# Three output tiles side by side in place of two as the first products behind a layer norm

## The chip, the core and the metric

One Trainium2 chip, one core of it. The metric is the device time of one execution in microseconds; of several runs the median is given. Times in the trace count from the start of the profiled execution's span.

## What is computed

Two residual blocks follow each other on a sequence of 512 tokens of width 1024. The first has two layers (`DEPTH = 2`), each a mixer, a layer norm, a squared-ReLU MLP and a layer norm:

```python
for layer in range(DEPTH):
    if layer % 2 == 0:
        h = _rwkv_moba_mixer(x, ...)
    else:
        h = _dilated_mixer(x, c_w_in[j], c_w_out[j], pos)
    x = _layer_norm(DEEPNORM_ALPHA * x + h, ln1_g[layer], ln1_b[layer])
    x = _layer_norm(DEEPNORM_ALPHA * x + _sq_relu_mlp(x, mlp_w1[layer], mlp_w2[layer]),
                    ln2_g[layer], ln2_b[layer])

def _layer_norm(x, g, b):
    mu = jnp.mean(xf, -1, keepdims=True)
    var = jnp.mean(jnp.square(xf - mu), -1, keepdims=True)
    return ((xf - mu) * lax.rsqrt(var + LN_EPS) * g + b).astype(x.dtype)
```

The second block, again of two layers, begins each layer with an RMS norm, and its mixer joins differential attention, retention, a short convolution and gates. Everything is in float32.

## The kernel before, in words

**Layout and products.** The activations lie transposed: `xT` holds 8 slices (`DT`) of 128 features by 512 tokens. Every projection is a row of output tiles of 128 features by 512 tokens, one PSUM bank each. An output tile needs one unit of weights (128 by 1024), and per slice three matmuls, because both factors are split into a high and a low half: high by high, high by low, low by high. So a tile is 24 matmuls of 512 columns (`product`, lines 340 to 342).

**Weights.** SyncE loads them into a ring of three slots of two units (`fill`). For each unit ScalarE writes the high half (`split_hi`, line 313) and VectorE subtracts it to get the low half (`split_lo`, line 321). There are `AHEAD = 3` buffers for split units; unit n goes to buffer n % 3, so the split of unit n + 3 waits on `unit_used` until the last matmul of unit n is done. `product` waits on `lo_ready` for its unit.

**The order of the work.** Nothing is planned at run time: each stage is a list of (work, tick) pairs, and every engine runs its own function of each pair in that order (`emit`). A wait in an engine's list holds up all that stands behind it on that engine.

**Behind a layer norm.** `layer_norm` gives its output slice by slice: VectorE centres and scales a slice (lines 898, 919), ScalarE writes the high half of the result (936) and the result itself (938), VectorE the low half (926). At four places the first products of the next projection run while this goes on, in `two_products`: slice by slice, with output tiles 0 and 1 side by side (lines 358 and 359 for the high half of the slice, 362 for the low half). Tile 2 follows as an ordinary product, then tile 3 and so on. The four places:

- A, from 416.94 us: `squared_relu` (first half of the MLP, layer 0). Behind each tile, ScalarE applies ReLU (1761), then splits a weight unit (313), then writes a high half (1764); VectorE squares (1769), splits (321), writes a low half (1772). Eight banks rotate.
- B, from 786.33 us: `project` of the dilated mixer, 40 tiles in three banks. ScalarE copies a tile out (644) and splits (313); VectorE splits (321) and then applies the rotary embedding to four tiles of five (676 to 680), with the bank as scratch. Tile t waits for the rotary steps of tile t - 3.
- C, from 1167.35 us: as A, layer 1.
- D, from 1537.49 us: `project` of the second block, layer 0. There a layer norm and an RMS norm follow each other; the products take the layer norm's output times a gain, and each tile is multiplied by the RMS factor as it is copied out by VectorE (667). The mean of squares is summed on TensorE between the slices (983, passed as `between`); ScalarE takes its root (959), VectorE the reciprocal (968). TensorE's list then holds the mean of squares of the first head (1873, needs tile 0 squared by ScalarE, 1863), tile 2, the mean for the second head (1873), tile 3.

The splits of units 3, 4, ... stand in ScalarE's and VectorE's lists behind the copies of tiles 0, 1, ...

Of the kernel before, what the change touches and what calls it, by code (L numbers as in the profile page):

```python
# [208 lines left out]
class Core:  # L209
# [136 lines left out]
            if part is None or end in part:  # L346
                last.then_inc(self.unit_used, 1)

    def two_products(self, pe, outs, n, rhs, hi_ready, lo_ready, between=None):


        pe.wait_ge(self.lo_ready, n + 2)
        for i in range(DT):
            w = slice(i * P, (i + 1) * P)
            pe.wait_ge(hi_ready, i + 1)
            for u, out in zip((n, n + 1), outs):
                hi, lo = self.w_hi[:, u % AHEAD, w], self.w_lo[:, u % AHEAD, w]
                pe.matmul(out, hi, rhs.hi(i), start=(i == 0), stop=False)  # L358
                pe.matmul(out, lo, rhs.hi(i), start=False, stop=False)
            pe.wait_ge(lo_ready, i + 1)  # L360
            for u, out in zip((n, n + 1), outs):
                last = pe.matmul(out, self.w_hi[:, u % AHEAD, w], rhs.lo(i), start=False, stop=(i == DT - 1))  # L362
                if i == DT - 1:
                    last.then_inc(self.unit_used, 1)
            if between is not None:
                between(pe, i)
# [232 lines left out]
def project(k, first, src, rhs, out, turned=(), cos="cos", sin="sin", rows=64, banks=(0, 1, 2), free=None,  # L599
            rhs_ready=None, factor=None, arrived=None, bank_free=None, between=None, two=None):  # L600

    src_hi, src_lo, copied, chain, roped = (k.sem() for _ in range(5))
    if src:
        rhs_ready = src_lo  # L610
    order = [t for t in range(len(out)) if t in turned]
    n_out, nb = len(out), len(banks)

    def tensor(pe, t):
        if two is not None and t == 0:
            k.two_products(pe, [k.bank(b) for b in banks[0:2]], first, rhs, two, rhs_ready, between)
        elif two is not None and t == 1:
            return
        elif t < n_out:
            if t - nb in order:  # L620
                pe.wait_ge(roped, order.index(t - nb) + 1)
            elif t >= nb:
                pe.wait_ge(copied, t - nb + 1)
            elif bank_free is not None:
                bank_free(pe, t)
            k.product(pe, k.bank(banks[t % nb]), first + t, rhs, rhs_ready=rhs_ready if t == 0 else None,
                      between=between if t == 0 else None)

    def scalar(act, t):
        if t == 0 and src:  # L630
            for n, v in enumerate(src):
                act.wait_ge(arrived[n], 16)
                act.activation(rhs.hi(n), v, ACT.Copy).then_inc(src_hi, 1)
                if n == 0:
                    k.split_hi(act, 0)
            for n in range(1, AHEAD):
                k.split_hi(act, n)
        if 1 <= t <= n_out:
            o = t - 1
            if free is not None:  # L640
                free(act, o)
            if factor is None:
                act.wait_ge(k.unit_used, first + t)
                act.activation(out[o], k.bank(banks[o % nb]), ACT.Copy).then_inc(copied, 1)
            k.split_hi(act, first + o + AHEAD)

    chains = []

    def vector(dve, t):
        if t == 0:  # L650
            chains.append(Chain(dve, chain))
            if src:
                for n, v in enumerate(src):
                    dve.wait_ge(src_hi, n + 1)
                    dve.tensor_tensor(rhs.lo(n), v, rhs.hi(n).bitcast(F32), ALU.subtract).then_inc(src_lo, 1)
                    if n == 0:
                        k.split_lo(dve, 0)
                for n in range(1, AHEAD):
                    k.split_lo(dve, n)
                dve.wait_ge(k.vec_loaded, 16)  # L660
                dve.tensor_scalar(k.vec[:, 0:HALVED], k.vec[:, 0:HALVED], 0.5, None, ALU.mult).then_inc(k.halved, 1)
                dve.wait_ge(k.halved, 1)
        ch = chains[0]
        if 1 <= t <= n_out:
            if factor is not None:
                dve.wait_ge(k.unit_used, first + t)
                dve.tensor_tensor(out[t - 1], k.bank(banks[(t - 1) % nb]), factor, ALU.mult).then_inc(copied, 1)
            k.split_lo(dve, first + t - 1 + AHEAD)
        if t - 1 in order:
            bank, o, c, si = k.bank(banks[(t - 1) % nb]), out[t - 1], k.c(cos), k.c(sin)  # L670
            dve.wait_ge(copied, t)
            if arrived is not None:
                dve.wait_ge(k.first_loaded, 16)
            for r in range(0, rows, 64):
                a, b = slice(r, r + 32), slice(r + 32, r + 64)
                ch(dve.tensor_tensor(bank[a], o[b], si[b], ALU.mult))
                ch(dve.tensor_tensor(bank[b], o[a], si[a], ALU.mult))
            ch.sync()
            ch.then(dve.tensor_tensor(o[0:rows], o[0:rows], c[0:rows], ALU.mult))
            dve.tensor_tensor(o[0:rows], o[0:rows], bank[0:rows], ALU.add).then_inc(roped, 1)  # L680

    w = Work(n_out + 1, tensor, scalar, vector, end=first + n_out)
    w.copied, w.roped = copied, roped
    return w
# [1052 lines left out]
def squared_relu(k, first, rhs, out, hi_ready=None, rhs_ready=None, free=None):  # L1737

    relu_done, squared, out_hi, out_lo = (k.sem() for _ in range(4))
    buf = [k.tile(0), k.tile(1)]

    def tensor(pe, t):
        if t == 0 and rhs_ready is not None:
            k.two_products(pe, [k.bank(0), k.bank(1)], first, rhs, hi_ready, rhs_ready)
        elif t == 1 and rhs_ready is not None:
            return
        elif t < MLP_HALF:
            if t >= 8:  # L1750
                pe.wait_ge(relu_done, t - 7)
            elif free is not None:
                free(pe, t)
            k.product(pe, k.bank(t % 8), first + t, rhs)

    def scalar(act, t):
        if t < MLP_HALF:
            act.wait_ge(k.unit_used, first + t + 1)
            if t >= 2:
                act.wait_ge(out_lo, t - 1)  # L1760
            act.activation(buf[t % 2], k.bank(t % 8), ACT.Relu).then_inc(relu_done, 1)  # L1761
            k.split_hi(act, first + t + AHEAD)
            act.wait_ge(squared, t + 1)
            act.activation(out.hi(t), buf[t % 2], ACT.Copy).then_inc(out_hi, 1)

    def vector(dve, t):
        if t < MLP_HALF:
            dve.wait_ge(relu_done, t + 1)
            dve.tensor_tensor(buf[t % 2], buf[t % 2], buf[t % 2], ALU.mult).then_inc(squared, 1)  # L1769
            k.split_lo(dve, first + t + AHEAD)  # L1770
            dve.wait_ge(out_hi, t + 1)
            dve.tensor_tensor(out.lo(t), buf[t % 2], out.hi(t).bitcast(F32), ALU.subtract).then_inc(out_lo, 1)

    w = Work(MLP_HALF, tensor, scalar, vector, end=first + MLP_HALF)
    w.relu_done, w.out_lo = relu_done, out_lo
    return w
# [874 lines left out]
```

## Time and profile before

| | us |
|---|---|
| median of 3 runs | 3162.48 (3156.83 to 3165.34) |
| the profiled execution | 3163.89 |
| its span, first to last instruction | 3162.1 |
| TensorE busy | 3074.4 |
| VectorE busy | 1774.3 |
| ScalarE busy | 1163.9 |
| mean granted TensorE clock | 0.986 |

Busy time of TensorE comes from modelled ends of its matmuls; how densely they run is better read from the distance of their starts. Those starts, and what the other engines do meanwhile, are in the timeline; the granted clock of a stretch and the busy time in it are in the table by stretches.

### The profile page before, as it was taken

The page shows a single profiled execution, that of the slowest core. Times are in us where ns is not written, and L with a number is a line of the kernel's source. Part 1 is how long each engine was busy: PE and PEld are TensorE (multiplying, and loading weights), DVE is VectorE, ACT ScalarE, POOL GpSimd, SP SyncE. Part 2 cuts the span into 40 slices and gives each one's busy share as a digit, 9 for nine tenths or more (in the row PEclk, how much of TensorE's full clock was granted, in tenths as well). Part 3 has the DMA queues.
Part 4 walks back from the last instruction along what each step waited for, and adds up shares of the span by engine and source line. Part 5 has one row for each costly group of instructions (what it writes and reads, how often), then busy time and mean ns, then how long its engine had stood idle before and what let it go on. Part 6 is the DMA issues. An engine that isn't in the chain of part 4 may idle for free.

```text
span 3162.1 us, 40571 instructions
## 1 busy us (share of the span) xinstructions
PE 3074.4 (97%) x16544; PEld 2424.7 (77%) x16544; DVE 1774.3 (56%) x2718; ACT 1163.9 (37%) x1833; POOL 179.1 (6%) x129
## 2 busy tenths in 40 slices
PE   8988899999999899999899999999999999999999
PEld 6777678887777678887677688788877768878887
DVE  3765453344777764243577545654647755566463
ACT  4443242232444443132453423432335442343232
POOL 1211010002000020001100000000010000000000
PEclk9999899999999999999999999999999999999999
DMA  4210022222111112222222122223232112222322
GB/s 171 80 55 20 28 80 93 94 94 102 67 67 67 67 54 100 98 96 93 90 75 73 67 93 94 94 80 114 79 116 80 67 67 93 93 94 81 112 84 77
DMA packets 41556, 264.77 MB, mean 84 GB/s; under 512 B 4600, under 2 KB 4984, under 8 KB 13980
## 3 DMA queue, kind: packets, MB, share of 16 engines
q1 hardware_dynamic: 41364, 262.18, 24.2%
q8 instruction: 131, 2.15, 0.3%
q14 instruction: 53, 0.43, 0.0%
q10 hardware_dynamic: 8, 0.01, 0.0%
HBM read 260.07 MB, written 3.42 MB: 83 GB/s over the span
## 4 chain that ended last, share of the span: by engine, by line
PE 80%; DVE 5%; ACT 2%; issue 1%; DVEq 0%; ACTq 0%
PE psum L340 24%; PE psum L341 24%; PE psum L342 24%; PE psum L1042 1%; DVE tiles L1106 1%; PE psum L2116 1%; PE psum L2117 1%; PE psum L2115 1%; ACT tiles L1082 1%; PE psum L1051 1%; DVE w_lo L321 1%; PE psum L1033 1%; PE psum L362 1%; PE psum L358 1%; PE psum L692 0%
## 5 line engine op out<-in xcount | busy, mean ns | idle before, releaser
L340 PE MATMUL psum<-hi,w_hi 128*128 128x512 f32 x3608 | 1447.0, 401 | 16.4 <-DVE w_lo L321 8.6
L341 PE MATMUL psum<-lo,w_hi 128*128 128x512 f32 x3608 | 1427.9, 396 | 0.0
L342 PE MATMUL psum<-hi,w_lo 128*128 128x512 f32 x3608 | 1427.4, 396 | 0.0
L321 DVE TENSOR_TENSOR w_lo<-ring,w_hi 128x1024 fp32r<-128x1024 f32 (+1 forms) x495 | 593.4, 1200 | 427.4 <-ACT w_hi L313 427.2
L313 ACT ACTIVATE w_hi<-ring 128x1024 fp32r<-128x1024 f32 (+1 forms) x495 | 505.4, 1021 | 889.3 <-PE psum L342 826.2
L340 PEld LDWEIGHTS psum<-hi,w_hi 128*128 128x128 f32 x3608 | 678.6, 188 | 188.1 <-DVE lo L592 8.9
L341 PEld LDWEIGHTS psum<-lo,w_hi 128*128 128x128 f32 x3608 | 678.4, 188 | 168.3 <-issue 7.0
L342 PEld LDWEIGHTS psum<-hi,w_lo 128*128 128x128 f32 x3608 | 678.1, 188 | 166.0
L781 DVE SCALAR_TENSOR_TENSOR xT<-xT,psum 128x512 f32<-128x512 f32 x96 | 65.9, 687 | 211.2 <-PE psum L342 211.2
L1082 ACT ACTIVATE tiles<-tiles,small 128x256 f32<-128x256 f32 (+3 forms) x176 | 94.9, 540 | 146.2 <-DVE small L1106 145.8
L1769 DVE TENSOR_TENSOR tiles<-tiles 128x512 f32<-128x512 f32 x64 | 44.3, 693 | 169.8 <-ACT tiles L1761 169.8
L1761 ACT ACTIVATE tiles<-psum 128x512 f32<-128x512 f32 x64 | 38.3, 599 | 212.1 <-PE psum L342 209.3
L1069 ACT ACTIVATE tiles<-psum 128x128 f32<-128x128 f32 (+1 forms) x80 | 35.0, 438 | 180.9 <-PE psum L1033 180.9
L2145 DVE TENSOR_TENSOR psum<-psum,tiles 128x512 f32<-128x512 f32 x48 | 33.6, 700 | 116.1 <-PE psum L342 116.0
L1042 PE MATMUL psum<-tiles 128*128 128x256 f32 (+7 forms) x352 | 90.7, 441 | 0.0
L797 POOL TENSOR_TENSOR tiles<-tiles 128x512 f32<-128x512 f32 x18 | 31.3, 1739 | 830.8 <-ACT tiles L756 830.8
L1051 PEld LDWEIGHTS psum<-tiles 128*128 128x128 f32 x400 | 54.9, 196 | 22.4 <-ACT tiles L1069 18.0
L1800 ACT ACTIVATE tiles<-psum,vec 128x512 f32<-128x512 f32 x44 | 34.2, 778 | 99.1 <-DVE psum L1813 99.1
L1807 ACT ACTIVATE hi<-tiles 128x512 fp32r<-128x512 f32 x44 | 27.8, 632 | 113.0 <-DVE tiles L1828 113.0
L1051 PE MATMUL psum<-tiles 128*128 128x128 f32 x400 | 62.7, 289 | 2.5 <-ACT tiles L1073 2.5
L826 POOL TENSOR_TENSOR tiles<-xT 128x512 f32<-128x512 f32 x4 | 6.1, 1526 | 1026.8 <-DVE xT L781 1026.8
L1042 PEld LDWEIGHTS psum<-tiles 128*128 128x128 f32 (+1 forms) x352 | 46.9, 192 | 21.4 <-issue 15.6
(262 smaller groups left out, 2630.4 us busy)
## 6 DMA issues: line engine op xcount, KB each, us to landing
ring<-in_weights SPq DMA_DIRECT2D x211, 1024.0 KB, 4.8
ring<-in_weights SPq DMA_DIRECT2D x28, 704.0 KB, 4.0
ring<-in_weights SPq DMA_DIRECT2D x4, 896.0 KB, 4.5
ring<-in_weights SPq DMA_DIRECT2D x3, 832.0 KB, 4.3
xT<-in_x SPq DMA_DIRECT2D x8, 256.0 KB, 5.7
tiles<-bias_repeated SPq DMA_DIRECT2D x8, 256.0 KB, 6.7
out<-xT SPq DMA_DIRECT2D x8, 256.0 KB, 2.8
held<-in_const SPq DMA_DIRECT2D x1, 1344.0 KB, 7.9
```

The costliest lines, as they stand in the source:

```text
L313: act.activation(self.w_hi[:, n % AHEAD, 0:UNITS[n] * P], self.raw(n), ACT.Copy).then_inc(self.hi_ready, 1)
L321: dve.tensor_tensor(self.w_lo[:, n % AHEAD, w], self.raw(n), self.w_hi[:, n % AHEAD, w].bitcast(F32), ALU.subtract).then_inc(self.lo_ready, 1)
L340: pe.matmul(out, hi, rhs.hi(first + at), start=(at == 0), stop=False)
L341: pe.matmul(out, hi, rhs.lo(first + at), start=False, stop=False)
L342: last = pe.matmul(out, lo, rhs.hi(first + at), start=False, stop=(at == end))
L781: dve.scalar_tensor_tensor(out=k.x(t), in0=k.x(t), scalar=scale, in1=k.bank(t % nb), op0=ALU.mult, op1=ALU.add).then_inc(added, 1)
L1042: pe.matmul(s_bank[g][:, lo:hi], q[:, i * P:(i + 1) * P], key[:, lo:hi], start=True, stop=True).then_inc(scores_done, 1)
L1051: last = pe.matmul(o_bank[:, i * P:(i + 1) * P], heads[h][1][:, b], probT[u % 2][:, b], start=(j == 0), stop=(j == i))
L1069: act.activation(probT[(u + 1) % 2][:, 0:(i + 1) * P], t_bank[:, 0:(i + 1) * P], ACT.Copy).then_inc(turned_copied, 1)
L1082: act.activation(prob[g][:, lo:hi], prob[g][:, lo:hi], ACT.Exp, bias=s[:, top:top + 1], scale=-1.0, accum_out=s[:, 3 + g:4 + g]).then_inc( ...
L1761: act.activation(buf[t % 2], k.bank(t % 8), ACT.Relu).then_inc(relu_done, 1)
L1769: dve.tensor_tensor(buf[t % 2], buf[t % 2], buf[t % 2], ALU.mult).then_inc(squared, 1)
```

## The change

`two_products` becomes `first_products`, which takes any number of output banks; both callers pass three banks, and tile 2 is no longer a product of its own. The wait at the start asks for as many split units as there are banks. In each slice the high-half matmuls of all three tiles are issued, then the wait for the slice's low half, then the three low-half matmuls. The number of matmuls is the same, and nothing else is edited.

```diff
-    def two_products(self, pe, outs, n, rhs, hi_ready, lo_ready, between=None):
+    def first_products(self, pe, outs, n, rhs, hi_ready, lo_ready, between=None):
-        pe.wait_ge(self.lo_ready, n + 2)
+        pe.wait_ge(self.lo_ready, n + len(outs))
         for i in range(DT):
             w = slice(i * P, (i + 1) * P)
             pe.wait_ge(hi_ready, i + 1)
-            for u, out in zip((n, n + 1), outs):
+            for u, out in zip(range(n, n + len(outs)), outs):
                 hi, lo = self.w_hi[:, u % AHEAD, w], self.w_lo[:, u % AHEAD, w]
                 pe.matmul(out, hi, rhs.hi(i), start=(i == 0), stop=False)
                 pe.matmul(out, lo, rhs.hi(i), start=False, stop=False)
             pe.wait_ge(lo_ready, i + 1)
-            for u, out in zip((n, n + 1), outs):
+            for u, out in zip(range(n, n + len(outs)), outs):
                 last = pe.matmul(out, self.w_hi[:, u % AHEAD, w], rhs.lo(i), start=False, stop=(i == DT - 1))
                 if i == DT - 1:
                     last.then_inc(self.unit_used, 1)
@@ project
         if two is not None and t == 0:
-            k.two_products(pe, [k.bank(b) for b in banks[0:2]], first, rhs, two, rhs_ready, between)
-        elif two is not None and t == 1:
+            k.first_products(pe, [k.bank(b) for b in banks[0:3]], first, rhs, two, rhs_ready, between)
+        elif two is not None and t in (1, 2):
             return
@@ squared_relu
         if t == 0 and rhs_ready is not None:
-            k.two_products(pe, [k.bank(0), k.bank(1)], first, rhs, hi_ready, rhs_ready)
-        elif t == 1 and rhs_ready is not None:
+            k.first_products(pe, [k.bank(0), k.bank(1), k.bank(2)], first, rhs, hi_ready, rhs_ready)
+        elif t in (1, 2) and rhs_ready is not None:
             return
```

## Rows read from the trace of the kernel before

**Rows 1.** The page, its parts 1 (busy time) and 4 (chain that ended last).

```profile
PE 3074.4 (97%) x16544; PEld 2424.7 (77%) x16544; DVE 1774.3 (56%) x2718; ACT 1163.9 (37%) x1833; POOL 179.1 (6%) x129
...
PE 80%; DVE 5%; ACT 2%; issue 1%; DVEq 0%; ACTq 0%
```

**Rows 2.** Timeline of TensorE at A: start, duration (us), engine, line, operation.

```profile
416.94 0.76 PE L358 MATMUL psum<-hi,w_hi 128*128 128x512 f32 x1 [2.19 <-ACT hi L936]
417.50 0.63 PE L359 MATMUL psum<-hi,w_lo 128*128 128x512 f32 x1
...
420.06 0.41 PE L359 MATMUL psum<-hi,w_lo 128*128 128x512 f32 x1
...
430.25 0.40 PE L340 MATMUL psum<-hi,w_hi 128*128 128x512 f32 x1
...
435.85 0.40 PE L340 MATMUL psum<-hi,w_hi 128*128 128x512 f32 x1
```

**Rows 3.** Timeline of ScalarE and VectorE at A; brackets: idle before, what ended it.

```profile
410.28 1.22 DVE L321 TENSOR_TENSOR w_lo<-ring,w_hi 128x1024 fp32r<-128x1024 f32 x1 [0.39 <-ACT w_hi L313]
...
430.22 0.60 ACT L1761 ACTIVATE tiles<-psum 128x512 f32<-128x512 f32 x1 [1.38 <-PE psum L362]
430.71 1.05 ACT L313 ACTIVATE w_hi<-ring 128x1024 fp32r<-128x1024 f32 x1
...
431.80 1.23 DVE L321 TENSOR_TENSOR w_lo<-ring,w_hi 128x1024 fp32r<-128x1024 f32 x1 [0.25 <-ACT w_hi L313]
```

**Rows 4.** Timeline at B: TensorE, ScalarE's copy of tile 0, VectorE's last rotary step.

```profile
786.33 0.77 PE L358 MATMUL psum<-hi,w_hi 128*128 128x512 f32 x1 [2.21 <-ACT hi L936]
...
792.30 0.40 PE L358 MATMUL psum<-hi,w_hi 128*128 128x512 f32 x1
...
799.77 0.63 PE L362 MATMUL psum<-lo,w_hi 128*128 128x512 f32 x2
800.20 0.60 ACT L644 ACTIVATE tiles<-psum 128x512 f32<-128x512 f32 x1 [1.97 <-PE psum L362]
800.24 0.39 PE L340 MATMUL psum<-hi,w_hi 128*128 128x512 f32 x1
...
805.20 0.68 DVE L680 TENSOR_TENSOR tiles<-tiles,psum 64x512 f32<-64x512 f32 x1
...
805.93 0.50 PE L340 MATMUL psum<-hi,w_hi 128*128 128x512 f32 x1
```

**Rows 5.** Timeline of TensorE at C.

```profile
1171.18 0.39 PE L359 MATMUL psum<-hi,w_lo 128*128 128x512 f32 x1
...
1180.68 0.39 PE L340 MATMUL psum<-hi,w_hi 128*128 128x512 f32 x1
```

**Rows 6.** D: stretch (length; PE, PEld, DVE, ACT, POOL busy; clock, DMA, GB/s), then timeline.

```profile
1543.06:1558.50 15.44, 15.44 (x55) 9.95 (x53) 5.59 (x9) 9.10 (x15) 1.92 (x4) 1.00 0.00 1
...
1557.48 1.02 PE L983 MATMUL psum<-tiles,common 128*128 128x512 f32 x2
...
1563.37 0.63 ACT L1863 ACTIVATE tiles<-tiles 128x512 f32<-128x512 f32 x1 [3.20 <-DVE tiles L667]
...
1564.05 2.07 PE L1873 MATMUL psum<-tiles,common 128*128 128x512 f32 x2 [5.55 <-ACT tiles L1863]
1565.14 1.42 PE L340 MATMUL psum<-hi,w_hi 128*128 128x512 f32 x1
...
1566.75 0.62 ACT L1863 ACTIVATE tiles<-tiles 128x512 f32<-128x512 f32 x1
...
1572.44 0.79 PE L340 MATMUL psum<-hi,w_hi 128*128 128x512 f32 x1
```

**Rows 7.** Stretches behind two idle times; TensorE's one wait between 850 and 853 us.

```profile
1563.54:1566.95 3.41, 2.90 (x5) 1.67 (x6) 3.27 (x7) 2.19 (x4) 0.00 (x0) 0.50 0.00 0
...
852.13:865.00 12.87, 12.87 (x56) 9.94 (x57) 10.23 (x20) 5.37 (x11) 0.00 (x0) 1.00 0.07 11
...
PE psum L1033 <- DVE tiles L1126: 1.6, 1, 1.6
```

## The prediction

> **What bounds the kernel now.** I read the page first: TensorE is busy 97% of the span, and the chain of work that ended last lies 80% on TensorE [rows 1]. So a microsecond in which TensorE doesn't stream is, nearly everywhere, a microsecond of the end. Then I read the timeline of the four places that the diff touches, which I call A (first half of the first MLP, from 416.94 us), B (projection of the dilated mixer, from 786.33), C (first half of the second MLP, from 1167.35) and D (projection of the second block, layer 0, from 1537.49). In each the reader is to see three things: how densely the matmuls start while the layer norm still delivers its eight slices, what happens on ScalarE and VectorE as the first output tile is complete, and when TensorE starts the fourth tile (t = 3). That last moment is my yardstick: by then both kernels have done the same 72 matmuls, and from there on the code is the same.
>
> At A the matmuls start 0.427 us apart from 417.50 to 420.06, when the clock is at its 1.2 GHz level, and 0.2333 us apart later (24 of them between 430.25 and 435.85, 2.4 GHz) [rows 2]. Seven had started before 420.06; of the 48 of the side-by-side phase 41 were left, worth 41 x 0.2333 = 9.57 us, and they took 430.25 - 420.06 = 10.19. So TensorE loses 0.62 us at A to waits for the norm. By the same count C loses 9.50 - 39 x 0.2333 = 0.40 us between 1171.18 and 1180.68 [rows 5], and B nothing: 34 matmuls in the 7.94 us from 792.30 to 800.24, and 34 x 0.2333 = 7.93 [rows 4]. At D TensorE is busy 15.44 of 15.44 us from the rise of the clock to the last mean [rows 6]; then it stands idle 5.55 us for the squares of the first head, which need the norm's factor, which needs the last mean.
>
> **What the change removes.** Half as many matmuls again per slice: nine instead of six, 2.10 us instead of 1.40. The waits for the norm go: 0.62 at A, 0.40 at C, 0 at B. No instruction is added or taken away. The added wait at the start, for a third split weight unit, costs nothing: that unit's lo half is finished at 410.28 + 1.22 = 411.50, five microseconds before the first product [rows 3], and it is alike at the other three. Bank 2 has been read long before.
>
> **What it adds: the fourth unit isn't split.** There are three buffers for split weights. ScalarE may overwrite one when `unit_used` says that its unit is done, and VectorE's subtraction follows; t = 3 waits for both. Before, two buffers came free at 430.2 and the third tile's 5.60 us of matmuls covered the copy, the split and, at B, the rotary steps. After, all three tiles end together and nothing is left to cover them. Until then ScalarE and VectorE have nothing else queued, so the wait is the bare chain.
>
> A: at 420.06 seven of 72 have started, 65 x 0.2333 = 15.17, so the 72nd slot ends at 435.23. The first tile's last matmul starts three slots earlier, at 434.53. Relu starts 0.43 after it (B's copy started at 800.20, after a last matmul at 799.77 that met no wait [rows 4]), so at 434.96. The split starts 0.49 later (430.22 to 430.71), the subtraction 1.09 after that (430.71 to 431.80) and takes 1.23 [rows 3]: 437.77, and t = 3 starts at 437.85 against 435.85. **A: +2.0 us.** The further splits follow at about 2.3 us each, well inside 5.6 us per tile.
>
> C: 63 slots from 1171.18 end at 1185.88; the same chain gives 1188.5 against 1180.68 + 5.60 = 1186.28 [rows 5]. **C: +2.2.**
>
> B: the fourth tile reuses bank 0 and so waits for the rotary steps of the first tile, which VectorE does after the split. Gapless, 58 slots from 792.30 end at 805.83; the copy starts at 805.83 - 0.70 + 0.43 = 805.56, which is 5.36 later than the 800.20 of before. The whole chain behind it (split, subtraction, rotary steps to the end of the last at 805.20 + 0.68 = 805.88) keeps its length, and t = 3, which started at 805.93 the moment that the steps were done [rows 4], starts at 811.29. **B: +5.4.**
>
> D: TensorE has no slack in the ramp, so 24 more matmuls put off the last mean by 24 x 0.2333 = 5.6 us: 1557.48 becomes 1563.08. The chain to the first head's square and mean moves with it (1563.37 and 1564.05 become 1568.97 and 1569.65) [rows 6]. Before, the third tile then ran, and the second head's mean came behind it. After, the second head's mean follows at once in TensorE's order and waits for its square, which ends at 1566.75 + 0.62 + 5.6 = 1572.97; t = 3 starts 1.09 behind it (1564.05 to 1565.14, at the lower clock), at 1574.06 against 1572.44. **D: +1.6.** Queued behind that waiting mean is all of TensorE's work. So the third tile fills no idle time at D; it only moves it.
>
> **The clock.** After the idle 5.55 us at D the granted clock was 0.50 from 1563.54 to 1566.95, 2.9 us beyond the restart; after an idle 1.6 us at 850.5 it stayed at 1.00 [rows 7]. At the lower level a matmul takes 0.427 instead of 0.2333, so each such microsecond loses 0.45. B's new idle time (805.9 to 811.3) is as long as D's: 2.9 x 0.45 = 1.3 us. D restarts twice; from 1574.06 to 2.9 us behind 1573.0 it loses 0.8. At A and C TensorE idles 2.6 us, between the two rows: bounds are 0 and 2.9 x 0.45 = 1.3 each, and as 2.6 is a little nearer to 1.6 I let one of the two fall: 1.3. Together 3.4. [...]
>
> **Sum.** 2.0 + 2.2 + 5.4 + 1.6 = 11.2 of bare waits, 3.4 of clock: +14.6 us. The profiled execution took 3163.89 (span 3162.1), 1.4 above the median of 3162.48; so 3178.5 on its own scale and 3177.1 on the median's, which I forecast: **3177 us**. Nothing behind the four places looks able to give it back: TensorE streams without a gap over 1 us to the next norm at A and C; behind B VectorE is late by the same amount, and the 1.6 us gap at 850.5 could swallow at most itself.
>
> **Rivals.** (1) *The clock falls everywhere.* A and C 1.3 each; B and D stay low as long as the slowest of the four ramps did, at B itself, where the first 14 matmuls took 5.97 us (786.33 to 792.30 [rows 4]), 0.426 each: 6.0 x 0.45 = 2.7, and 4.9 x 0.45 = 2.2. 11.2 + 2.6 + 4.9 = 18.7, so 3181. For it: idle times of 2.6 us are long beside the 1.6. (2) *The clock holds* at A and C, B and D pay half of their 2.1, and the gap at 850.5 swallows 1.6: 11.2 + 1.0 - 1.6 = 10.6, so 3173. For it: the row of 850.5. (3) *The other side: the third tile at D really fills the idle time.* Place: the ramp at D. If TensorE has 0.70 us free in each of the eight slices, the last mean doesn't move, and t = 3 starts at 1574.06 - 5.6 = 1568.5, 4.0 before 1572.44 instead of 1.6 behind. Sum 14.6 - 5.6 = 9.0, within 0.3%, 3171.5. It decides at 5.1 us of slack over the eight slices; the row shows none, though matmul ends are modelled, and that is what speaks for it. (4) *Only the waits go.* If the fourth unit were split in time after all (it would take a free fourth buffer), A and C would gain 0.6 and 0.4 and D up to 5.55: -6.6, 3155.9. The Trainium skill (Perfetto Trace Analysis, section "Optimization Strategy") tells one to find the gaps on the contended engine and to interleave regimes, which is this reading of the change. Against it: ScalarE's split before waited for TensorE's last use of the buffer, and three buffers are three. That the change doesn't do what it says I rule out: weights and banks are ready in time.
>
> **How the numbers follow.** About 0.3% (9.5 us) is what a measurement of this kernel can tell from no change. Forecast, 11 to 17 us: 0.46. Rival 1, 17 to 20: 0.19. Rival 2, 8 to 11: 0.21, a third of it below 9.5. Rival 3: 0.11, two thirds below 9.5. Rival 4: 0.03, and below -9.5 only by scatter. Slower 0.82, same 0.16, faster 0.02. Range: the low end is rival 2 less 1.3 us (the clock rose 3.1 us after the first matmul at A and 6.0 at B, 2.9 x 0.45 = 1.3, which the changed kernel may meet otherwise) and less some 2.5 of the runs' scatter (3156.83 to 3165.34): 3169. The high end is rival 1 with as much: 3185.
>
> **What would show it.** In the changed kernel's trace TensorE should wait at A and C some 2.6 us for the split's subtraction, at B 5.5 us for the last rotary step, at D again about 5.5 us for the first head's square and 1 to 2 us for the second's; the ramps should stream nine matmuls a slice with no wait for the norm, and the last mean at D should come 5.6 us later. I am wrong if a wait at A or C is under 1 us (a cover that I overlooked), if D's mean keeps its place, or if the tail of a stage gives the time back.

## The result: slower by 0.41%

| | median, us | runs |
|---|---|---|
| before | 3160.44 | 6 (3156.83 to 3165.34) |
| three tiles side by side | 3172.88 | 6 (3170.74 to 3174.42) |
| ratio | 1.0041 | 95% interval 1.0031 to 1.0050 |

The profiled execution of the changed kernel took 3172.63 us, its span is 3170.8. I forecast 3177 (3169 to 3185) and slower by over 0.3%. In the longer comparisons of the experiments below, where the kernel before ran 27 and 22 times, its median was 3159.2 and 3160.08: its profiled execution, 3163.89, on which the prediction rests, lies 4 to 5 us above them.

The page of the changed kernel has as many instructions and nearly the same busy times. What it has more of is idle time of TensorE ahead of line 340, ended by the low half of the weights. This is the line of the page's part 5 for it, of the kernel before and then of the changed one (busy time and mean ns, idle time before and what ended most of it; the 32 matmuls fewer are those of tile 2, which now stand in lines 358 to 362):

```profile
L340 PE MATMUL psum<-hi,w_hi 128*128 128x512 f32 x3608 | 1447.0, 401 | 16.4 <-DVE w_lo L321 8.6
L340 PE MATMUL psum<-hi,w_hi 128*128 128x512 f32 x3576 | 1435.4, 401 | 26.3 <-DVE w_lo L321 13.2
```

The changed kernel's wait in the list of waits (total, times, longest):

```profile
PE psum L340 <- DVE w_lo L321: 13.2, 3, 8.3
```

One of the three waits is that of 8.3 us at the kernel's start, which the kernel before has too (8.6 us there); the other two are A's and C's, 2.42 us each. Here is A in the timeline (start, duration, engine, line; in brackets the idle time before and what ended it), which answers to [rows 2] and [rows 3]:

```profile
428.68 0.86 PE L362 MATMUL psum<-lo,w_hi 128*128 128x512 f32 x3
429.11 0.60 ACT L1761 ACTIVATE tiles<-psum 128x512 f32<-128x512 f32 x1 [6.67 <-PE psum L362]
429.61 1.05 ACT L313 ACTIVATE w_hi<-ring 128x1024 fp32r<-128x1024 f32 x1
430.69 1.22 DVE L321 TENSOR_TENSOR w_lo<-ring,w_hi 128x1024 fp32r<-128x1024 f32 x1 [0.26 <-ACT w_hi L313]
431.97 0.79 PE L340 MATMUL psum<-hi,w_hi 128*128 128x512 f32 x1 [2.42 <-DVE w_lo L321]
```

The first of the three last matmuls (from 428.68) completes the first tile, and ReLU starts 0.43 us after it. ReLU and the high and low half of the fourth unit follow one another, and TensorE has nothing to do meanwhile. In the kernel before, the same ReLU, split and subtraction ran from 430.22 to 433.03 under the third tile's matmuls [rows 3]. B (answers to [rows 4]) and D (to [rows 6]):

```profile
801.51 0.86 PE L362 MATMUL psum<-lo,w_hi 128*128 128x512 f32 x3
801.94 0.60 ACT L644 ACTIVATE tiles<-psum 128x512 f32<-128x512 f32 x1 [6.00 <-PE psum L362]
806.93 0.68 DVE L680 TENSOR_TENSOR tiles<-tiles,psum 64x512 f32<-64x512 f32 x1
807.67 0.79 PE L340 MATMUL psum<-hi,w_hi 128*128 128x512 f32 x1 [5.30 <-DVE tiles L680]
...
1569.27 1.02 PE L983 MATMUL psum<-tiles,common 128*128 128x512 f32 x2
1575.85 2.07 PE L1873 MATMUL psum<-tiles,common 128*128 128x512 f32 x2 [5.55 <-ACT tiles L1863]
1579.22 2.08 PE L1873 MATMUL psum<-tiles,common 128*128 128x512 f32 x2 [1.30 <-ACT tiles L1863]
1580.31 1.42 PE L340 MATMUL psum<-hi,w_hi 128*128 128x512 f32 x1
```

At D the idle 5.55 us stands as it stood, only later, and a second one of 1.30 us has joined it. The last mean of squares (line 983) starts 24.21 us after the first matmul of the ramp, where it was 19.99.

**Where the time went, place by place.** The yardstick of the prediction, from the first side-by-side matmul to the first matmul of t = 3, needs one correction: how long the clock stays at its lower level in the ramp differs from one execution to the next, whether the ramp was changed or not: ramps with two tiles stayed there between 2.92 us (at B) and 6.43 us (at D) in the run of "A cover given back" below. These are the stretches up to the rise of the clock (length, busy times, then the granted clock, DMA, GB/s), of the kernel before and then of the changed one:

```profile
416.94:420.07 3.13, 3.13 (x8) 2.42 (x9) 3.13 (x7) 3.07 (x5) 0.00 (x0) 0.50 0.02 5
786.33:792.12 5.79, 5.79 (x14) 4.55 (x15) 5.79 (x11) 5.18 (x8) 0.00 (x0) 0.50 0.05 19
1167.35:1171.00 3.65, 3.65 (x9) 2.84 (x10) 3.65 (x7) 3.50 (x5) 0.00 (x0) 0.50 0.02 4
1537.49:1543.06 5.57, 5.57 (x11) 3.33 (x12) 5.57 (x11) 4.84 (x9) 0.00 (x0) 0.50 0.94 365
```

```profile
410.54:414.85 4.31, 4.31 (x10) 3.44 (x11) 4.31 (x9) 3.98 (x6) 0.00 (x0) 0.50 0.01 4
...
784.03:786.90 2.87, 2.87 (x7) 2.29 (x8) 2.87 (x6) 2.81 (x5) 0.00 (x0) 0.50 0.09 35
...
1170.06:1176.02 5.96, 5.96 (x14) 4.70 (x15) 5.96 (x11) 5.34 (x8) 0.00 (x0) 0.50 0.01 3
...
1545.06:1548.07 3.01, 3.01 (x7) 2.43 (x8) 3.01 (x6) 3.01 (x6) 0.00 (x0) 0.50 1.00 394
```

Each microsecond at the lower level loses 0.45 us (a matmul takes 0.427 there instead of 0.2333). The column "of it the ramp's clock" is what this makes of the difference between the two ramps, and the rest is what is left without it:

| place | t = 3, us after the ramp's start: before, after | difference | of it the ramp's clock | rest | forecast |
|---|---|---|---|---|---|
| A | 18.91, 21.43 | +2.52 | +0.53 | +1.99 | +2.0 |
| B | 19.60, 23.64 | +4.04 | -1.31 | +5.35 | +5.4 |
| C | 18.92, 22.16 | +3.24 | +1.04 | +2.20 | +2.2 |
| D | 34.95, 35.25 | +0.30 | -1.15 | +1.45 | +1.6 |

Behind t = 3 the granted clock was at its lower level once more, at all four places:

```profile
431.97:435.33 3.36, 3.36 (x8) 2.68 (x9) 3.36 (x5) 2.69 (x4) 0.00 (x0) 0.50 0.14 20
...
807.67:810.79 3.12, 3.12 (x7) 2.48 (x8) 3.02 (x4) 0.00 (x0) 0.00 (x0) 0.50 0.33 68
...
1192.22:1196.50 4.28, 4.28 (x12) 3.38 (x13) 4.28 (x6) 3.33 (x5) 0.00 (x0) 0.60 0.27 44
...
1575.85:1582.20 6.35, 5.05 (x7) 2.26 (x8) 6.17 (x8) 4.53 (x6) 0.00 (x0) 0.50 0.42 134
```

From t = 3 on these are 3.36, 3.12, 3.42 (a mean of 0.60 over 4.28 us means 0.80 of them at 0.50) and 1.89 us, together 11.8, worth 5.3 us. The stretches behind the four places did become longer by 1.58, 0.97, 1.63 and 0.88, together 5.06. So the four places cost 2.52 + 4.04 + 3.24 + 0.30 + 5.06 = 15.2 us between these two executions, and the spans differ by 8.7: the missing 6.4 lie ahead of A, where the code is the same and the changed kernel's execution arrived at 410.54 us and the other at 416.94. In the eight experiments below whose code ahead of A is also the same, A's ramp begins between 408.4 and 415.9 us. The medians, which average this, say 12.4, with an interval of 9.8 to 15.8.

### The profile page after: what moved, and what is told of

It reads as the page before. It is cut to its first block, busy times and chain, and to the rows that moved or that the text cites. A ratio compares the mean times of both kernels' runs of the same rounds, so it can differ in the third digit from the quotient of the medians.

```text
span 3170.8 us, 40571 instructions
## 1 busy us (share of the span) xinstructions
PE 3072.2 (97%) x16544; PEld 2423.7 (76%) x16544; DVE 1773.6 (56%) x2718; ACT 1163.6 (37%) x1833; POOL 179.7 (6%) x129
## 3 DMA queue, kind: packets, MB, share of 16 engines
HBM read 260.07 MB, written 3.42 MB: 83 GB/s over the span
## 4 chain that ended last, share of the span: by engine, by line
PE 80%; DVE 5%; ACT 2%; issue 1%; DVEq 0%; ACTq 0%
PE psum L340 23%; PE psum L341 23%; PE psum L342 23%; DVE tiles L1106 1%; PE psum L1042 1%; ACT tiles L1082 1%; PE psum L2117 1%; PE psum L2115 1%; PE psum L2116 1%; PE psum L358 1%; PE psum L1051 1%; PE psum L359 1%; DVE w_lo L321 1%; PE psum L362 1%; PE psum L1033 1%
## 5 line engine op out<-in xcount | busy, mean ns | idle before, releaser
L1761 ACT ACTIVATE tiles<-psum 128x512 f32<-128x512 f32 x64 | 38.2, 597 | 220.5 <-PE psum L342 206.4
L644 ACT ACTIVATE tiles<-psum 128x512 f32<-128x512 f32 x67 | 39.2, 585 | 65.1 <-PE psum L342 59.1
```

## The experiments

The first four were timed together on one chip and the next four on another, each time beside the kernel before; of the last two there is one time each, so their evidence is the trace. "Idle" is TensorE's, as the timeline of its matmuls has it.

**Each place alone.** `project` got an argument `wide`, the number of tiles side by side, and `squared_relu` went back to two banks where A and C were to keep two tiles:

```diff
-            k.first_products(pe, [k.bank(b) for b in banks[0:3]], ...)
-        elif two is not None and t in (1, 2):
+            k.first_products(pe, [k.bank(b) for b in banks[0:wide]], ...)
+        elif two is not None and 1 <= t < wide:
```

*Three at A and C.*

> Three tiles side by side at A and C alone, two at B and D. My theory (all three buffers of split weights come free together, so the fourth unit's split lies bare on the path, and the clock falls behind the idle time): TensorE idle about 2.4 us for the split's subtraction at A and at C, first matmul of t = 3 about 2.0 and 2.2 us later after the ramp's start than in the kernel before (the ramp's own clock adds up to 1.3 either way), then some 1.5 us lost to the lower clock at each place: in all +6 to +8 us on the median. Rival (B and D cost it all, A and C are hidden by the 5.6 us of the next tile): 0 to +1 us, and no idle time over 1 us at A and C.

Measured: 3167.15 us (before 3159.2), ratio 1.0025 (1.0014 to 1.0036), so +8.0. Idle 2.42 at A and 2.44 at C, both ended by line 321; t = 3 came 20.80 and 22.16 us after the ramp's start, which is 1.97 and 2.21 more than before once the ramp's clock is taken out. The rival falls. The clock fell behind C, and didn't behind A, though the idle time is the same:

```profile
434.05 0.50 PE L340 MATMUL psum<-hi,w_hi 128*128 128x512 f32 x1 [2.42 <-DVE w_lo L321]
```

The stretches behind t = 3 at A and C, with the granted clock third from the end:

```profile
434.05:437.50 3.45, 3.45 (x15) 2.82 (x16) 3.45 (x6) 2.71 (x4) 0.00 (x0) 1.00 0.12 19
1186.78:1191.03 4.25, 4.25 (x12) 3.36 (x13) 4.25 (x6) 3.33 (x5) 0.00 (x0) 0.60 0.27 50
```

*Three at B.*

> Three at B alone. My theory (the rotary steps of tile 0, which t = 3 waits for in its bank, have lost the 5.6 us of tile 2 that covered them): TensorE idle 5.3 us up to the last rotary step, t = 3 some 5.4 us later than before but for the ramp's clock, and 1 to 1.4 us of lower clock behind it: +5 to +7.5 us on the median. Rival (the dilated stage waits for VectorE later anyway, at the 1.6 and 8.0 us waits for the softmax, and swallows it): +2 or less, with those two waits shorter.

Measured: 3167.43, ratio 1.0029 (1.0019 to 1.0038), +8.2, above the upper end. Idle 5.29 up to the last rotary step; t = 3 came 4.32 later, 5.35 without the ramp's clock. The clock fell and rose again 3.5 us behind t = 3, worth 1.6. The later waits for the softmax are still 1.58 and 7.98 us (1.60 and 7.98 before), so the stage swallows nothing: the rival falls.

*Three at D.*

> Three at D alone. My theory (the last mean of squares comes 5.6 us later, as TensorE has no slack in the ramp, and tile 2 no longer lies between the means of the two first heads): last mean 5.6 us later after the ramp's start, idle 5.55 us unchanged, a second wait of 1.3 us at the second head's mean, t = 3 some 1.5 us later but for the ramp's clock, then 0.9 us of lower clock: +1 to +3 us on the median. Rival (tile 2 fills the idle 5.55 us): -4 us, with the last mean in its place.

Measured: 3163.22, ratio 1.0018 (1.0009 to 1.0026), +4.0, a microsecond above what I had put down. Idle 5.55 and 1.30; t = 3 came 0.38 later, 1.40 without the ramp's clock, and the last mean 4.31, which is 5.3 without it. The rival, a gain of 4 us with the mean in its place, falls.

Taken apart like this, the trace's terms are those of the changed kernel to within 0.05 us. The medians, 8.0 + 8.2 + 4.0 = 20, add up to more than its 12.4; the three intervals begin at 4.4, 6.0 and 2.8, together 13, and its own ends at 15.8. I take it for scatter, but it wasn't settled by more runs.

**A cover given back at A and C.** Three tiles at A and C and two at B and D; of the third tile the last four slices (`held`) are multiplied when the other two tiles are done:

```diff
+            beside = outs if i < DT - held else outs[:2]
...
+        for i in range(DT - held, DT) if len(outs) > 2 else ():
+            w, u = slice(i * P, (i + 1) * P), n + 2
+            pe.matmul(outs[2], hi, rhs.hi(i), start=False, stop=False)
+            pe.matmul(outs[2], lo, rhs.hi(i), start=False, stop=False)
+            last = pe.matmul(outs[2], hi, rhs.lo(i), start=False, stop=(i == DT - 1))
```

> As the first of these (three at A and C, two at B and D), but of tile 2 only slices 0 to 3 are multiplied beside the others; its 12 matmuls of slices 4 to 7 follow when tiles 0 and 1 are done (2.8 us). My theory: these 2.8 us cover the 2.4 us of ReLU, split and subtraction, so the idle time at A and C goes, the clock doesn't fall there, and t = 3 starts 0.4 to 0.6 us earlier than in the kernel before: -1 us on the median, 7 to 9 us below the first of these. Rival (matmuls of three tiles in turn, or the norm's own pace, cost the time, not the missing cover): as the first of these within 2 us, with the time lost inside the ramp.

Measured: 3158.87, ratio 0.9998 (0.9989 to 1.0006), 8.3 us below the first run. The idle time is gone, and the subtraction ends just as the held matmuls (lines 369 to 371) run out:

```profile
432.96 1.23 DVE L321 TENSOR_TENSOR w_lo<-ring,w_hi 128x1024 fp32r<-128x1024 f32 x1 [0.25 <-ACT w_hi L313]
...
433.98 0.40 PE L371 MATMUL psum<-lo,w_hi 128*128 128x512 f32 x1
434.24 0.50 PE L340 MATMUL psum<-hi,w_hi 128*128 128x512 f32 x1
```

t = 3 comes 18.31 us after the ramp's start at A, 0.60 earlier than before, and 19.01 at C (0.38 earlier without the ramp's clock); the clock fell behind neither. The missing cover is the cause at A and C, and the 0.4 to 0.6 us are all that side-by-side tiles had to win there.

**Work behind the mean at D.** Two tiles everywhere; in layer 0 of the second block the steps of the first two heads come one tile later:

```diff
-(heads, lambda u: 3 * (u // 2) + u % 2 + 1)
+(heads, lambda u: 3 * (u // 2) + u % 2 + 1 if u > 1 or l else u + 2)
```

> Two tiles at all four places, as before; at D the squares and means of the first two heads come one tile later in every engine's order, so that the ordinary product of tile 2 follows the last mean of squares at once. My theory (what TensorE idles for at D is the reciprocal's chain, and only work that stands behind the mean in its order can fill that): the idle 5.55 us shrinks to under 1 us, t = 3 starts some 7 us earlier after the ramp's start, the clock doesn't fall: -6 to -8 us on the median. Rival (the chain of the first heads is what the stage waits for, so that its delay comes back later): within 2 us of no change, with new waits in the attention behind it.

Measured: 3153.94 (before 3160.08), ratio 0.9980 (0.9971 to 0.9989), -6.1. Tile 2 follows the last mean without a gap, and t = 3 the first head's mean:

```profile
1531.52 0.77 PE L358 MATMUL psum<-hi,w_hi 128*128 128x512 f32 x1 [3.04 <-ACT hi L956]
...
1551.67 1.02 PE L983 MATMUL psum<-tiles,common 128*128 128x512 f32 x2
1552.12 0.79 PE L340 MATMUL psum<-hi,w_hi 128*128 128x512 f32 x1
...
1558.24 1.13 PE L1873 MATMUL psum<-tiles,common 128*128 128x512 f32 x2
1558.81 0.80 PE L340 MATMUL psum<-hi,w_hi 128*128 128x512 f32 x1
```

t = 3 starts 27.29 us after the ramp's start instead of 34.95. The rival, that the attention gives it back, falls: TensorE's idle times of over 0.9 us behind t = 3 are those of before (1.30 and 0.95 us, in each of the two layers). What follows t = 3 took 3.7 us longer in this execution for two other reasons: the second head's mean now stands there, and the clock fell once more at 2547.81, for 6.83 us (worth about 3), where the kernel before has the same idle times and no fall.

**Both.**

> Both at once: three tiles at A and C with the third held back for its last four slices, two at B, and at D the first heads' means one tile later. If the gains add up: 1 us at A and C and 7 at D, -7 to -9 us on the median. Rival (one eats the other's gain, or the scatter of the clock hides it): as the run with the heads later alone.

Measured: 3151.02, ratio 0.9970 (0.9958 to 0.9981), -9.1: the fastest of these kernels, at the far end of what I expected. It lies 2.9 us below the run with the heads later alone; its trace shows 0.58 us of this at A and 0.36 at C (the ramp's clock taken out), and the rest is not explained.

**A fourth buffer** (`AHEAD = 4`, and `RING = 2` to make room).

> Two tiles at all places, four buffers for split weights, and for lack of room two slots in the ring of raw weights in place of three: the control for the next one. Any theory: the products themselves are unchanged; within 5 us of the kernel before unless the shorter ring makes ScalarE's split wait for the load.

> Three tiles at all four places with four buffers (ring of two slots). My theory (at A and C the missing fourth buffer is the whole loss, at B the rotary steps in the first tile's bank, at D the late mean): against the two-tile kernel with four buffers, no idle time over 0.5 us behind the ramp at A and C and t = 3 there 0.4 to 0.6 us earlier; at B still idle about 5.3 us, at D still 5.55 and 1.3; in all 6 to 10 us above that kernel. Rival (the loss at A and C is ReLU and the banks, not the weights): idle 2.4 us at A and C as with three buffers, 12 to 16 us above that kernel.

Measured: 3163.69 for two tiles (ratio to before 1.0012, 1.0003 to 1.0021; ScalarE's longest wait for raw weights is 9.1 us instead of 2.5, so the shorter ring costs something) and 3175.32 for three (1.0046, 1.0034 to 1.0059). With four buffers the idle time at A and C is gone and B's is untouched; here A, then B, of the three-tile kernel:

```profile
436.23 0.86 PE L362 MATMUL psum<-lo,w_hi 128*128 128x512 f32 x3
436.93 0.39 PE L340 MATMUL psum<-hi,w_hi 128*128 128x512 f32 x1
...
804.95 0.86 PE L362 MATMUL psum<-lo,w_hi 128*128 128x512 f32 x3
811.11 0.80 PE L340 MATMUL psum<-hi,w_hi 128*128 128x512 f32 x1 [5.30 <-DVE tiles L680]
```

So it is the weights' buffers at A and C, not ReLU or banks, and something else at B. The medians differ by 11.6, more than the 6 to 10 expected and near the rival's 12 to 16, so it is the idle times that decide. Counted from the start of A's ramp the two traces differ by 8.3 (B 4.70, 1.42 behind it, D 1.23, 1.62 behind it, the rest -0.6). That t = 3 comes 0.4 to 0.6 earlier at A and C I could not see: A came 0.66 earlier and C 0.07, which is no more than the ramps' clock gave them (it rose 1.48 and 0.12 us earlier).

**Part of the cover at B, and no cover at D.** The third tile at B held back like at A and C above; and three tiles at D with the first heads' steps two tiles later (`u + 3`).

> Three tiles at B alone (two at A, C and D), of which the third is held back for its last four slices: 12 matmuls, 2.8 us, run when tiles 0 and 1 are done. My theory (at B the cover is missing from the copy to the last rotary step of tile 0, 5.3 us): the idle time shrinks by those 2.8 us, to about 2.5, and still ends with the last rotary step. Rival (a fixed cost of the third tile in its bank): idle 5.3 as without the holding back, or none at all.

> Three tiles at D alone, and the first two heads' means behind tiles 3 and 4 in every engine's order, so that nothing but the weights keeps t = 3 from following the last mean of squares. My theory (with tile 2 used up in the ramp nothing is left to run beside the reciprocal, since VectorE splits the fourth unit behind it): TensorE idle some 6 us up to the split's subtraction at the first matmul of t = 3, which starts about 33 us after the ramp's start, 5 to 6 later than in the kernel with two tiles and the heads later. Rival (the heads' order was the whole trouble at D): idle under 1 us, and t = 3 as early as there.

Measured: 3162.83 and 3167.39 us, beside 3160.09 of the kernel before. TensorE at t = 3 of B, idle 2.74 up to the last rotary step (line 687 there):

```profile
804.22 0.50 PE L340 MATMUL psum<-hi,w_hi 128*128 128x512 f32 x1 [2.74 <-DVE tiles L687]
```

And of D, idle 6.12 up to the subtraction:

```profile
1560.38 1.02 PE L983 MATMUL psum<-tiles,common 128*128 128x512 f32 x2
1567.52 0.77 PE L340 MATMUL psum<-hi,w_hi 128*128 128x512 f32 x1 [6.12 <-DVE w_lo L321]
```

At B 5.30 became 2.74 for 2.8 us of matmuls put behind the first tile. At D t = 3 comes 31.27 us after the ramp's start, though the clock rose 2.93 us after it and not 5.95 as in the kernel with two tiles and the heads later, where t = 3 came after 27.29; with the clock taken out it is 5.4 us later, as expected. That it is earlier than the 35.33 of three tiles at D alone is for the greater part work put behind t = 3: both heads' means stand there now, and the wait of 1.30 us with the second (at 1584.59). Without tile 2 the heads' order helps little.

## Why the prediction was right

- *What the change removes*: 0.62 and 0.40 us of waits for the norm at A and C. The held tile shows 0.60 and 0.38. In the changed kernel A's 72nd matmul starts 18.61 us after the first; without any wait, with 4.31 us at the lower level, it would be 18.5. The waits are there only when the clock rises early: in the four-buffer pair, where it rose late in the two-tile kernel's ramps (4.67 and 6.07 us after their start, before 3.13 and 3.65), nothing was left to win.
- *The fourth unit isn't split* (A, C): 1.99 and 2.20 for 2.0 and 2.2; the wait ends with the subtraction, as forecast; idle time 2.42 for "some 2.6". Shown as the cause by the held tile and by the fourth buffer.
- *The rotary steps* (B): 5.35 for 5.4, idle 5.30 for 5.5. The wait shrinks by what is put beside it.
- *The late mean* (D): t = 3 1.45 later for 1.6, idle 5.55 and 1.30 for "about 5.5" and "1 to 2", the last mean 5.4 later (without the ramp's clock) for 5.6. Rival 3, the third tile filling the idle time, would have shown as the mean in its place.
- *The clock* is the step that was off: 5.3 us for 3.4. I let it fall at one of A and C and stay low for 2.9 us; it fell at both and stayed low for 3.1 to 3.4. In A alone of the first experiment it didn't fall: with idle times of 2.42 us both happen, which is what I had put down as an open bound. The prediction placed 2.6 us between an idle time after which the clock held (1.6) and one after which it fell (5.55), as if the length of one idle time decided. Its own trace has rows against that: behind idle times of 1.31 and 0.95 us, at 1755.80 and 1757.40, the clock fell, and when the same code ran again, at 2559.67 and 2561.27, it held behind 1.31 and 0.94 us:

```profile
1758.10:1761.51 3.41, 3.41 (x9) 2.31 (x7) 0.00 (x0) 1.45 (x3) 0.00 (x0) 0.50 0.03 7
2561.00:2566.00 5.00, 4.73 (x21) 3.30 (x21) 0.82 (x3) 2.33 (x4) 0.00 (x0) 1.00 0.00 0
```

The Trainium skill (TensorE: Matmul & The Clock Gate, section "Loop structure matters more than you think") names a long wait for a DMA between matmuls as what lets the engine go cold. Here idle times of 2.42 to 2.44 us that VectorE ended did so in three of four cases. Of the rivals, 1 had its condition (the clock fell at all four places) but not its price: behind t = 3 the clock stayed low for 3.12 us at B and 1.89 at D, where it had 6.0 and 4.9. Rival 2 needed the gap at 850.5 to swallow time, and it is 1.59 us in the changed kernel.

- *The sum* was 14.6 for a measured 12.4. Between the two profiled executions the four places cost 15.2, by the forecast's terms plus the clock. I take the difference to 12.4 for scatter, of the ramps' clock and of parts that the change doesn't touch (the first 411 us alone held 6.4); 15.2 lies within the interval, but no run shows it. With the clock as measured, the sum would have been 16.5 and further off, so a part of the nearness is luck. Setting the sum on a median of three, 3162.48, put 2 us more on the forecast than the six runs have.
- *Rival 4* has its truth: gaps on TensorE at D can be filled, only not by taking tile 2 into the ramp. Left as an ordinary product and put ahead of the head's mean it gains 6 us.

## What to carry to other kernels

Work that is pulled forward into waits is taken from where it stood, and there it may be the only cover of a chain on other engines: look at what ran beside the moved tile before counting the waits that it fills. Side-by-side output tiles that end together need one buffer more than there are tiles, in the weights (shown at A and C) and, as I read B, in the banks, which no run tried; where there is none, let the last tile end later than the others. An idle stretch is filled by independent work that stands behind the wait in the engine's order, not by moving that work ahead of what the wait needs.

## What the hardware showed that I had not expected

Idle times of TensorE of the same length, 2.42 to 2.44 us amid dense matmuls, left the granted clock at 1.00 once (A of the first experiment) and at 0.50 for some 3.4 us the other three times (C there, A and C of the changed kernel). After idle times of 1.3 and 0.95 us it fell in one execution and stayed in another at the same place (2547.81 and 2561). After the start of the same ramp the clock rose after anything from 2.87 to 6.4 us in these profiles, which moves the next 72 matmuls by up to 1.6 us. And code that no change touches reached A between 408.4 and 416.9 us: one execution's trace fixes a term to 0.1 us within a place, and its span says little about differences under 9 us.
